# Third feature tile's high words in a place of their own, and the last output tile in two token parts

**Profiler page.** How to read it: one execution, slowest core, us unless ns; L and a number is a source line. 1 busy time by engine, 2 the same in 40 slices (tenths; PEclk the granted TensorE clock), 3 DMA queues, 4 the chain that set the end, 5 groups by cost and what they waited for, 6 DMA issues and landing times.

```text
span 938.3 us, 19775 instructions
## 1 busy us (share of the span) xinstructions
PE 896.8 (96%) x7474; PEld 775.0 (83%) x7474; DVE 635.3 (68%) x1489; ACT 427.8 (46%) x822; POOL 400.4 (43%) x375
## 2 busy tenths in 40 slices
PE   7999999999999969999999999999979999999995
PEld 5999999999999749999899958999966666664575
DVE  5799999999999989311463032535478999985523
ACT  6555454554454386313322102114437888882312
POOL 1798887888878878002020000600144332202320
PEclk9999999999999989999999999998888999999998
DMA  9445543554345640343238103521147000216002
GB/s 375 123 116 152 175 121 112 130 168 151 113 118 149 198 189 1 136 146 130 85 123 209 34 1 109 192 89 47 46 122 249 2 2 2 95 44 245 1 1 96
DMA packets 43313, 107.88 MB, mean 115 GB/s; under 512 B 20706, under 2 KB 21762, under 8 KB 38946
## 3 DMA queue, kind: packets, MB, share of 16 engines
q1 hardware_dynamic: 42946, 106.20, 35.1%
q10 hardware_dynamic: 288, 0.54, 0.2%
HBM read 81.87 MB, written 12.17 MB: 100 GB/s over the span
## 4 chain that ended last, share of the span: by engine, by line
PE 88%; DVE 5%; POOL 3%; issue 2%; ACT 1%; DMA 0%; DVEq 0%; ACTq 0%
PE ps L650 60%; PE ps L1011 4%; PE ps L990 4%; POOL C L2069 3%; PE ps L1106 3%; PE ps L887 3%; PE ps L981 2%; PE ps L673 2%; PE ps L982 2%; PE ps L610 1%; DVE C L1613 1%; PE ps L951 1%; PE ps L819 1%; PE ps L883 1%; PE ps L1004 1%
## 5 line engine op out<-in xcount | busy, mean ns | idle before, releaser
L1537 DVE SCALAR_TENSOR_TENSOR ps<-VP,tapc,ps 128x512 f32<-128x512 f32 x240 | 180.8, 753 | 6.9 <-ACT ps L1258 1.9
L650 PE MATMUL ps<-Hh,ringAh 128*128 128x256 f32 x752 | 156.9, 290 | 0.5 <-issue 0.3
L650 PE MATMUL ps<-Hh,ringAl 128*128 128x256 f32 x752 | 155.3, 288 | 0.0
L650 PE MATMUL ps<-Xl,ringAh 128*128 128x256 f32 x752 | 154.0, 286 | 0.0
L2021 POOL TENSOR_TENSOR ringAl<-ringA,ringAh 128x1024 fp32r<-128x1024 f32 x46 | 110.1, 2409 | 56.0 <-ACT ringAh L1210 46.6
L650 PEld LDWEIGHTS ps<-Hh,ringAh 128*128 128x128 f32 x752 | 119.8, 188 | 13.4 <-issue 13.4
L650 PEld LDWEIGHTS ps<-Xl,ringAh 128*128 128x128 f32 x752 | 120.5, 188 | 0.0
L650 PEld LDWEIGHTS ps<-Hh,ringAl 128*128 128x128 f32 x752 | 119.8, 188 | 0.0
L650 PE MATMUL ps<-Hh,ringEh 128*128 128x256 f32 x352 | 76.7, 300 | 2.1 <-DVE ringEl L1657 2.1
L1210 ACT ACTIVATE ringAh<-ringA 128x1024 fp32r<-128x1024 f32 x47 | 49.8, 1062 | 61.0 <-PE ps L650 58.1
L650 PE MATMUL ps<-Hh,ringEl 128*128 128x256 f32 x352 | 76.2, 300 | 0.0
(11 more groups left out here) (307 smaller groups left out, 2061.5 us busy)
## 6 DMA issues: line engine op xcount, KB each, us to landing
ringA<-in_w_a SPq DMA_DIRECT2D x15, 1536.0 KB, 6.7
G<-VP SPq DMA_DIRECT2D x60, 256.0 KB, 4.8
ringE<-in_w_f SPq DMA_DIRECT2D x24, 512.0 KB, 3.5
ringC<-in_w_c SPq DMA_DIRECT2D x8, 1024.0 KB, 5.0
cache_cmp<-in_cache_cmp SPq DMA_DIRECT2D x32, 128.0 KB, 3.0
cache_sel<-in_cache_sel SPq DMA_DIRECT2D x16, 256.0 KB, 3.1
cache_win<-in_cache_win SPq DMA_DIRECT2D x1, 4096.0 KB, 14.0
out_win_s<-in_win_state SPq DMA_DIRECT2D x1, 4032.0 KB, 16.8
```

The costliest lines, as they stand in the source:

```text
L650: mm = nc.tensor.matmul(dst, w, x[:, cols], start=begins, stop=ends)
L1537: nc.vector.scalar_tensor_tensor(acc[:] if k == last else ps[:, 7], src, w, ps[:, 7], ALU.mult, ALU.add).then_inc(near_step, 1)
```

**Old kernel.**

- time, median of 3 runs: 938.06 us (935.07 to 941.71)
- profiled execution, its own time: 940.35 us
- its span in the trace: 938.3 us
- TensorE (PE) busy: 896.8 us, 96%
- VectorE (DVE) busy: 635.3 us, 68%
- ScalarE (ACT) busy: 427.8 us, 46%
- GpSimd (POOL) busy: 400.4 us, 43%
- PE's share of the chain that ended last: 88%
- mean granted TensorE clock: 0.974

**Task.**

```python
def rms_norm(x, g):
    xf = x.astype(jnp.float32)
    y = xf * lax.rsqrt(jnp.mean(xf * xf, axis=-1, keepdims=True) + NORM_EPS)
    return (y * g.astype(jnp.float32)).astype(x.dtype)

def nsa_project(h, w_in):
    u = h @ w_in          # queries, gates z, six key/value slots, branch gates
    q, z, kv, gl = jnp.split(u, [D_ATTN, 2 * D_ATTN, 2 * D_ATTN + N_KV_SLOTS * D_KV], axis=-1)
    ...

# layer 1, and the end
hp = rms_norm(xp, norm_g[layer])
yp, kp, wp = nsa_prompt(hp, *nsa_args)      # ends in y = (o * silu(z)) @ w_out
xp = xp + yp
y_prompt = rms_norm(xp, final_norm_g)       # the same for the samples
```

**Change tried.** The high words of feature tile 2 get a buffer of their own, `ringEh2`, in space that the first layer's product (`Ch`) has left. ScalarE makes them ahead of its copies of the spread normalizer, waiting for the last output tile of layer 0 and no longer for feature tile 0; VectorE makes the low words ahead of copying the normalizer's columns. All other feature tiles keep their places and their order. At the end, output tile 7 is multiplied for its first 256 tokens (all of its 24 matmuls) and then for the other 288, each part with its own signal; VectorE adds and ScalarE squares each part apart. The sums over partitions stay as they were, behind the tile's matmuls.

```diff
+        ringEh2 = at("ringEh2", [P, KT, P], G1, F32R)
...
+        def w_f_high(n):
+            return ringEh2 if n == 2 else ringEh[n % 2]
...
             def f_part(n, k, pair, low):
-                return split_product(halves(pair), ringEh[n % 2][:, k, :], ringEl[:, n % 3, k, :],
+                return split_product(halves(pair), w_f_high(n)[:, k, :], ringEl[:, n % 3, k, :],
                                      Hh[:, k, :], low[:, k, :], k == 0, k == KT - 1)
...  TensorE, output tiles
-                    mm = out2_split(n, halves((n - 4) % 3))
+                    if n == KT - 1:
+                        out2_split(n, halves(0)[:1]).then_inc(out2_done, 1)
+                        mm = out2_split(n, halves(0)[1:])
+                    else:
+                        mm = out2_split(n, halves((n - 4) % 3))
                 mm.then_inc(out2_done, 1)
             for i in range(2, KT):
                 sum_out(i)
             pe.wait_ge(rstd_kept, 4)
-            pe.wait_ge(x2_added, KT)
+            pe.wait_ge(x2_added, KT + 1)
...  ScalarE, high words of the feature tiles
-                if n >= 2:
+                if n == 2:
+                    act.wait_ge(out1_done, KT)
+                elif n >= 3:
                     act.wait_ge(f_done, n - 1)
-                nc.scalar.activation(ringEh[n % 2][:], ringE[:, n % 3], ACT.Copy).then_inc(wEh_ready, 1)
+                nc.scalar.activation(w_f_high(n)[:], ringE[:, n % 3], ACT.Copy).then_inc(wEh_ready, 1)
...
             root(0, D, 2 * KT + CT)
+            high_wE(2)
             act.wait_ge(store_p, 16)
             act.wait_ge(rstd_ready, 3)
...  (token weights)
                 nc.scalar.activation(wh, wtok[:, k, :], ACT.Copy).then_inc(w_high_ready, 1)
-                high_wE(k + 2)
+                if k >= 1:
+                    high_wE(k + 2)
...  ScalarE, the last square
+            last = KT - 1
             act.wait_ge(x2_added, KT)
-            square_out(KT - 1, KT - 1)
+            act.wait_ge(sq_summed, 2 * KT + CT + last - 5)
+            nc.scalar.activation(sq2[:, last % 6, 0:TA], X[:, last, 0:TA], ACT.Square)
+            act.wait_ge(x2_added, KT + 1)
+            nc.scalar.activation(sq2[:, last % 6, TA:T], X[:, last, TA:T], ACT.Square).then_inc(squared, 1)
             root(7, D, 3 * KT + CT)
...  VectorE, low words of the feature tiles (low_wE reads w_f_high(n) too)
             invert_root(3)
+            low_wE(2)
             dve.wait_ge(rstd_ready, 4)
             nc.vector.tensor_copy(rcol[:], ps[:, 0, 0:5]).then_inc(rs_ready, 1)
...
-                if n < FT_KV - 1:
+                if 1 <= n < FT_KV - 1:
                     low_wE(n + 2)
...  VectorE, the last addition
-            add_out(KT - 1)
+            last = KT - 1
+            dve.wait_ge(out2_done, KT)
+            nc.vector.tensor_tensor(X[:, last, 0:TA], halves(0)[0][0], X[:, last, 0:TA], ALU.add).then_inc(x2_added, 1)
+            dve.wait_ge(out2_done, KT + 1)
+            nc.vector.tensor_tensor(X[:, last, TA:T], halves(0)[1][0], X[:, last, TA:T], ALU.add).then_inc(x2_added, 1)
             invert_root(4)
             dve.wait_ge(rstd_ready, 5)
-            dve.wait_ge(x2_added, KT)
+            dve.wait_ge(x2_added, KT + 1)
```

More of the change, by code:

```diff
@@ L1656, in low_wE @@
                 dve.wait_ge(wEh_ready, n + 1)
-                nc.vector.tensor_tensor(ringEl[:, n % 3], ringE[:, n % 3], ringEh[n % 2][:].bitcast(F32),
+                nc.vector.tensor_tensor(ringEl[:, n % 3], ringE[:, n % 3], w_f_high(n)[:].bitcast(F32),
                                         ALU.subtract).then_inc(wEl_ready, 1)
```

**Effect.** Change in run time: -0.49%.

The changed kernel takes 934.34 us (median of 20 runs, 928.76 to 937.06) against 938.66 us for the kernel before (20 runs beside them, 932.88 to 943.44). The ratio is 0.9951, with a 95% interval of 0.9934 to 0.9969: faster by 4.3 us by the medians, and by 3 to 6 us by the interval. The forecast was 934.1 us within 930.5 to 938.0, the same within 1%.

A forecast was written before the change was run, and what follows sets the result against it. TensorE was taken to bound the kernel (busy 96% of the span), so its idle time counted. Terms 2.1 + 1.6 + 0.3 = 4.0 us off 938.06 gave 934.1 us, range 930.5 to 938.0.

The forecast's parts named there:

- The wait came from VectorE's order: Third feature tile: high and low words made ahead of the normalizer let it start when row transposes end, removing about 2.1 us.
- the new place frees the copy of the high words from the second tile's end: Third feature tile: with its new place, the copy making its high words no longer waits for the second tile's end.
- The clock: Behind the third tile's idle time: clock 0.50 over 3.2 us caused by the idle; returns 1.6 us, about 6 in 10.
- No loss further on: Behind the third feature tile: later tiles wait on loads and copies released by earlier tiles, so the shift reaches the end.
- The tail: Last addition and square: path shortens by about 0.6 us, but 40 pending summing matmuls taking 1.37 us limit gain to 0.3 us.

**Why the prediction was right, and where a term was off.**

**The main cause.** The kernel became faster by 4.3 us mainly because TensorE no longer stands idle for 2.13 us ahead of the third feature tile, and no longer runs at half clock behind that idle time. In the traces, the stretch from the transposes of the normalizer to the first matmul of the compression stage fell from 72.94 to 69.07 us. With the third tile's part of the change alone, the tail being the old one, it fell to 69.07 us too, and the kernel took 0.9974 of the time before (0.995 to 0.9998).

**The wait came from VectorE's order: right, and narrower than the change.** The forecast said that high and low words made ahead of the normalizer would let the tile start as the transposes end. It did. Which of the moves does it: with only VectorE's subtraction moved ahead, and the high words left in the old ring, the wait fell from 2.13 to 0.32 us and the ratio was 0.9968 (0.9941 to 0.9995). With the new place, the early high words and the new tail, but VectorE's order put back, the wait was 2.13 us again and the ratio 1.0002 (0.9976 to 1.0028). In the kernel before, the high words were made here:

```profile
464.51 1.06 ACT L1332 ACTIVATE ringEh<-ringE 128x1024 fp32r<-128x1024 f32 x1
```

They were ready at 464.51 + 1.06 = 465.57 us. VectorE was idle, but its program had the copy of the normalizer's columns in front of the subtraction, and that copy could start only at 466.69, after 6.64 us of idle time; the subtraction began at 467.42. The Trainium skill, TensorE: Matmul & The Clock Gate, section "Architectural detail: the array is 16× 32×32, not 1× 128×128", says that VectorE's queue is strictly first in, first out. The trace agrees: VectorE idled for the last 1.12 us before the copy with the subtraction's operands ready.

The forecast also said that the new place frees the copy of the high words from the second tile's end. That reading was wrong, though the time did not hang on it: the wait that the change took out was for the first tile, and the line above has no idle time before it. What placed the copy there was ScalarE's own order, behind the spread normalizer and one piece of the token weights.

**The clock: right, and supported by filling the idle time.** Before, the granted clock was 0.50 (the lower level, 1.2 GHz, of the two) over the 3.2 us behind the idle time. From the tile's first matmul to the compression stage the kernel took 69.53 us before and 67.87 us after: 1.66 us, where the forecast had 1.6. The forecast gave 6 in 10 that idle time and not the one-column transposes lowered the clock. With 16 matmuls put into the idle time, the transposes, the late low words and the tile's start all kept their distances, and the clock stayed at 1.00 (2.4 GHz); the same stretch took 67.84 us. The whole kernel's ratio there, 0.9994 (0.9964 to 1.0024), is too wide to show 1.7 us; the finding rests on the traces, one execution of each kernel. They agree: the clock fell in both kernels with the wait of 2.13 us, and stayed at 1.00 in the four without it. So the transposes alone did not lower it in these traces. Whether the same idle time would lower it without the transposes ahead of it was not tried, and not every wait of about 2 us lowers it: behind one of 1.90 us later in the kernel before, at 848.18, the clock was 1.00 over the next 3.2 us. The Trainium skill, TensorE: Matmul & The Clock Gate, section "What's actually happening", says that a gate sets the clock by how busy TensorE has been recently; these traces agree, 0.50 behind 2.13 us of idle time and 1.00 where matmuls filled it.

**No loss further on: right for the work, with the clock cancelling by chance.** The first matmul of the compression stage came 3.0 us earlier though the transposes had come 0.9 us later (an earlier part of that execution), and the first batch of scores against compressed keys 3.0 us earlier too (630.4 against 627.4). The end of the trace came 3.4 us earlier, the tail's gain being added. In between, the lead rose to 4.5 us at the second batch (640.6 against 636.1), as the kernel before met a low clock there that the kernel after did not (below). It fell back to 2.9 us behind a wait of TensorE at the first matmuls of a later stage, which both traces show as idle time with no releaser, first the kernel before, then the kernel after:

```profile
848.18 0.43 PE L1051 MATMUL ps<-kcs,qblk 128*32 128x128 f32 x8 [1.90 <-issue]
848.54 1.99 PE L1106 MATMUL ps<-ZT,WOq 128*128 128x512 f32 x4
```

```profile
843.62 0.43 PE L1056 MATMUL ps<-kcs,qblk 128*32 128x128 f32 x8 [2.59 <-issue]
843.97 3.59 PE L1111 MATMUL ps<-ZT,WOq 128*128 128x512 f32 x4
```

There the kernel after idled 2.59 us, the next 3.2 us had a clock of 0.59, and four matmuls of 512 columns took 3.59 us; the kernel before idled 1.90 us, kept a clock of 1.00 and took 1.99 us for the same four. The two nearly cancelled, and that was luck.

**The tail: mechanism right, size too small.** The forecast had the path through the last addition and square shorten by about 0.6 us, and the pending summing matmuls let only 0.3 us of it through. Counted from the start of the sums, the last square ended after 1.59 us before and after 1.04 us in the changed kernel, 0.55 us less, and the pending sums did become the limit. The square before:

```profile
926.84 0.66 ACT L1450 ACTIVATE sq<-X 128x544 f32<-128x544 f32 x1 [3.26 <-DVE X L1941]
```

But the last sum ended 1.60 us behind the start of the sums where it had ended 2.08 us behind it before: 0.48 us. The mis-sized term was the cost of restarting: 8 summing matmuls took 0.44 us behind their 0.27 us of idle time, and in an unbroken row they added 1.60 - 1.37 = 0.23 us. The forecast took the idle time from the sum, and left out the 0.21 us that restarting cost. The 0.48 us are read from traces; no run's time is narrow enough to show them.

**The sum.** Forecast 2.1 + 1.6 + 0.3 = 4.0 us. Read from the two traces: the tile starts 2.21 us earlier behind the transposes, the stretch from its start to the compression stage is 1.66 us shorter, and the tail 0.48 us: 4.35 us. The difference of the medians, 938.66 - 934.34, is 4.32 us. The interval of the ratio is 3 us wide, and against the median of 35 other executions of the kernel before, 937.90 us, the gain would be 3.6 us, so this close agreement is partly luck.

**What to carry to other kernels.**

When an engine waits long for one instruction while the next one's operands lie ready, look at what the next one feeds: moving it ahead of the wait costs one line and the condition that keeps it from being done twice, and here gave 3.4 of 3.9 us, read from the traces, without any new buffer. Price a TensorE wait by the matmuls behind it as well: a 2.13 us wait cost another 1.7 us at half clock, which no row of waits shows and a row of windows does. Where work of the same engine is queued behind a dependency, a removed gap can also save the cost of restarting, here 0.21 us beside the 0.27 us of idle time.

**What the runs showed of the hardware that was not expected.**

The low clock also comes in the middle of dense matmuls. After each of four batches of small score matmuls (64 x 32, 32 of them in 2.42 us), the granted clock may fall or not. These are windows over the matmuls behind the first batch, first of the kernel before, then of the kernel after; the columns are the stretch, its length, the busy time of PE, PEld, DVE, ACT and POOL with the number of instructions, the granted clock (PEclk), the DMA share and GB/s.

```profile
632.90:636.10 3.20, 3.20 (x16) 3.20 (x17) 2.37 (x5) 0.77 (x2) 0.00 (x0) 0.56 0.14 58
```

```profile
629.90:633.10 3.20, 3.20 (x27) 3.20 (x27) 2.36 (x5) 0.77 (x2) 0.00 (x0) 1.00 0.11 45
```

Same code, same busy time, 16 matmuls against 27. The kernel before met this behind all four batches, the kernel after behind three, and in the profiled execution with the third tile's part alone behind none: its span was 927.4 us, though its median over 12 runs was 935.25. Of the other three kernels, one met it behind three batches and two behind all four. Of 20 timed executions of the changed kernel, the fastest took 928.76 us at a mean granted clock of 0.988, the slowest 937.06 us at 0.979. So 8 us of scatter between executions go largely with the clock, twice what the whole change is worth. It is why stretches of the trace with equal work, and not single totals, decided here.

How long the low clock lasts varies too, behind the same wait of 2.13 us: it was 0.50 over 3.2 us in the kernel before, and with VectorE's order put back it was 0.68 on average in the 2.1 us of idle time, 0.50 over the next 3.2 us and 0.65 over 3.3 us more. What decides this was not tried.
